# Neighbourhood attention: zeros by VectorE, the bias table behind the projections, values turned between the projections

**Profile.** The page is one execution under the profiler, slowest core; times in us unless marked ns, Lnnn a source line. Parts: engine busy times, 40 slices in busy tenths (PEclk is TensorE's granted clock), DMA queues, the critical chain, the costliest instruction groups (busy, mean ns, idle before and its releaser), DMA issues.

```text
span 2114.7 us, 30133 instructions; the slowest of 8 cores (2094.3 to 2114.7 us)
## 1 busy us (share of the span) xinstructions
PE 1873.1 (89%) x9752; PEld 917.4 (43%) x9932; DVE 867.9 (41%) x1518; ACT 836.0 (40%) x1668; POOL 250.3 (12%) x246
## 2 busy tenths in 40 slices
PE   5799877588999999999999987758889999999996
PEld 4344444344444444444444444434444444444443
DVE  4314999455442111311131387855456121122213
ACT  5237777365321101311123799964543110023202
POOL 0000223300011100110000022240000101011000
PEclk8899988699999999999999978858999999999998
DMA  7633001302056665657543300112203666565761
GB/s 201 136 76 41 2 1 21 109 1 41 1 62 78 80 83 68 109 71 95 75 111 70 40 1 2 21 33 77 41 1 43 87 80 81 69 100 82 125 82 80
DMA packets 183528, 136.40 MB, mean 65 GB/s; under 512 B 4432, under 2 KB 168528, under 8 KB 183376
## 3 DMA queue, kind: packets, MB, share of 16 engines
q0 software_dynamic: 165952, 89.14, 33.1%
q1 hardware_dynamic: 17424, 45.32, 6.8%
HBM read 198.29 MB, written 16.78 MB: 102 GB/s over the span
## 4 chain that ended last, share of the span: by engine, by line
PE 71%; ACT 8%; issue 6%; DMA 6%; DVE 5%; POOL 2%; SPq 1%; ACTq 0%; DVEq 0%; another core or an unknown queue 0%; POOLq 0%
PE ps L303 38%; PE ps L663 14%; PE ps L612 5%; PE ps L418 3%; ACT BIG L900 2%; DVE BIG L1201 2%; DMA WB<-w_gate_up 2%; PE ps L479 2%; DMA WB<-w_down 1%; PE ps L382 1%; ACT BIG L880 1%; PE ps L464 1%; PE ps L480 1%; DMA WB<-w_in 1%; PE ps L317 1%
## 5 line engine op out<-in xcount | busy, mean ns | idle before, releaser
L303 PE MATMUL ps<-hT,WB 128*128 128x512 bf16 x4377 | 1009.0, 389 | 50.8 <-POOL BIG L1373 22.2
L303 PEld LDWEIGHTS ps<-hT,WB 128*128 128x128 bf16 x4480 | 443.9, 100 | 585.4 <-issue 93.6
L939 ACT ACTIVATE BIG<-ps 128x512 f32<-128x512 f32 x176 | 104.4, 597 | 621.5 <-PE ps L303 621.5
L1263 DVE TENSOR_TENSOR BIG<-BIG,ps 128x512 bf16<-128x512 f32 x176 | 120.9, 687 | 460.7 <-PE ps L303 456.6
L663 PE MATMUL ps<-BIG,WB 128*128 128x512 bf16 x1380 | 303.1, 379 | 6.3 <-DMA WB<-w_down 2.6
L663 PEld LDWEIGHTS ps<-BIG,WB 128*128 128x128 bf16 x1408 | 137.5, 98 | 171.9 <-issue 6.7
L1308 POOL DMA_DIRECT2D WB<-w_gate_up x88 | 76.9, 878 | 730.0 <-PE ps L303 456.8
L1279 DVE TENSOR_TENSOR xT<-xT,ps 128x512 f32<-128x512 f32 x64 | 44.0, 688 | 265.4 <-PE ps L663 265.4
L700 ACT ACTIVATE BIG<-xT 128x512 bf16<-128x512 f32 x128 | 74.6, 623 | 114.7 <-DVE xT L1279 69.7
L612 PE MATMUL ps<-BIG,WB 128*128 128x512 bf16 x500 | 114.5, 387 | 6.0 <-DVE BIG L1095 5.4
L1324 POOL TENSOR_TENSOR BIG<-BIG 128x384 bf16<-128x384 f32 (+1 forms) x64 | 75.8, 1184 | 281.7 <-DVE BIG L1201 239.9
(11 more groups left out here) (119 smaller groups left out, 1726.7 us busy)
## 6 DMA issues: line engine op xcount, KB each, us to landing
WB<-w_gate_up POOLq DMA_DIRECT2D x88, 512.0 KB, 8.6
WB<-w_down POOLq DMA_DIRECT2D x16, 1408.0 KB, 11.8
WB<-w_in POOLq DMA_DIRECT2D x18, 512.0 KB, 7.5
BIG<-BIG SPq DMA_DIRECT2D x64, 129.8 KB, 2.4
BIG<-x SPq DMA_DIRECT2D x16, 512.0 KB, 6.3
spill<-xT SPq DMA_DIRECT2D x8, 1024.0 KB, 12.3
xT<-spill SPq DMA_DIRECT2D x8, 1024.0 KB, 12.9
out<-BIG SPq DMA_DIRECT2D x16, 512.0 KB, 3.0
```

The costliest lines, as they stand in the source:

```text
L303: last = e.matmul(bank[0:n, :], wap[:, kc, c0:c0 + n], hT[:, kc, blkslice(blk)], start=kc == 0, stop=kc == KC - 1)
L939: e.activation(out=SIL[gi % 2], in_=PS[(gi % 2) * 2][:], func=AF.Silu).then_inc(*tick("act_ffn", ("fsil", layer, gi)))
L1263: e.tensor_tensor(out=actT[:, j, b2 * 512:(b2 + 1) * 512], in0=SIL[gi % 2], in1=PS[(gi % 2) * 2 + 1][:], op=ALU.mult).then_inc(*tick("dve_ ...
```

**Starting point.**

| what | value |
|---|---|
| time, median of 3 runs | 2117.1 us (2116.57 to 2123.6) |
| the profiled execution's own time | 2116.28 us |
| its span, slowest core | 2114.7 us (cores from 2094.3 to 2114.7) |
| TensorE matmuls busy | 1873.1 us, 89% of the span |
| VectorE, ScalarE, GpSimd busy | 867.9, 836.0, 250.3 us |
| chain of work that ended last | PE 71%, ACT 8%, issue 6%, DMA 6%, DVE 5%, POOL 2% |

**Task.**

```python
h = _rmsnorm(x, mix_norm_g[l])
p = h @ w_in[l]
hq, hff, hfb, hi, hg, nq, nk, nv, ca, cg = jnp.split(p, split_idx, axis=-1)
y_hg = _hgrn2(hq, hff, hfb, hi, hg, lbs[l], hg_norm_g[l])
y_na = _neighbourhood_attention(nq, nk, nv, na_rpb[l])
...
# in _neighbourhood_attention, on key rows and columns gathered around each query
s = jnp.einsum('bhrjqd,bhrjkd->bhrjqk', qb, kg) * (NA_HEAD_DIM ** -0.5) + bias[None]
s = jnp.where(valid, s, NEG_INF)
p = jax.nn.softmax(s, axis=-1)
o = jnp.einsum('bhrjqk,bhrjkd->bhrjqd', p, vg)
```

**Patch.** The zeros of `Kbd` and `VTbd` are written by VectorE, and TensorE no longer waits for them: ScalarE and VectorE wait before their first copy of keys. The mask is added to the bias table after the first pair's projections. Three of the four turnings of a pair come between the projections, each after the next block's query projection; the fourth comes after the first two units of scores.

```diff
 pe_na
+            def turned(pr, kr8):
+                bankb = PS[3][:].bitcast(BF16)
+                e.wait_ge(*ev("navd", layer, pr, kr8))
+                e.wait_ge(*ev("nava", layer, pr, kr8))
+                if kr8 > 0 or pr > 0:
+                    e.wait_ge(*ev("navbd", layer, *((pr, kr8 - 1) if kr8 else (0, 3))))
+                for i8 in range(8):
+                    last = e.transpose(bankb[:, i8 * 128:(i8 + 1) * 128], VTbd[:, kr8 * 8 + i8, :], ident_b)
+                last.then_inc(*tick("pe_na", ("pvt", layer, pr, kr8)))
...
-            e.wait_ge(*ev("nazero", layer))
             e.wait_ge(*ev("wload", wi))
...
                     proj(e, PS[0], wq, blk, pr * 128).then_inc(*tick("pe_na", ("pq", layer, pr, blk)))
+                    if blk > 0:
+                        turned(pr, blk - 1)
...
-                for kr8 in range(4):
-                    (the same waits and eight transposes)
...
+                for u in range(2):
+                    scores(u)
+                turned(pr, 3)
+                scores(2)
                 for kr8 in (2, 3):
                     e.wait_ge(*ev("navbd", layer, pr, kr8))
-                for u in range(3):
-                    scores(u)
 act_na
-            e.wait_ge(*ev("nazero", layer))
+            e.wait_ge(*ev("dve_hg_end", layer))
...
                     e.copy(out=qT[:, blkslice(blk)], in_=PS[0][:]).then_inc(*tick("act_na", ("naq", layer, pr, blk)))
+                    if blk == 2:
+                        turned(1)
                     e.wait_ge(*ev("pk", layer, pr, blk))
+                    if pr == 0 and blk == 0:
+                        e.wait_ge(*ev("nazero", layer))
...
-                for kr8 in (1, 3):
-                    (copy of Vbd)
+                turned(3)
 dve_na
-            (mask added to the bias table)
+            e.wait_ge(*ev("pe_hg_end", layer))
+            e.wait_ge(*ev("dve_hg_end", layer))
+            e.wait_ge(*ev("hKTs", layer, NU - 1))
+            e.wait_ge(*ev("pool_hg_end", layer))
+            e.memset(SCR[:, 2048:6144], 0.0)
+            e.memset(VTbd_flat, 0.0).then_inc(*tick("dve_na", ("nazero", layer)))
...
                 for blk in range(4):
+                    if blk in (1, 3):
+                        turned(blk - 1)
...
-                for kr8 in (0, 2):
-                    (copy of Vbd)
...
                 if pr == 0:
+                    e.wait_ge(*ev("nab", layer))
+                    e.wait_ge(*ev("cng", layer))
+                    e.tensor_tensor(out=tblf3, in0=tblf3, in1=mk_ap(cng, 0, [[0, 30], [1, 64]]), op=ALU.add).then_inc(
+                        *tick("dve_na", ("tbl", layer)))
                     e.wait_ge(*ev("tbl", layer))
 pool_layer
-            (the waits for the recurrence)
-            e.memset(SCR[:, 2048:6144], 0.0)
-            e.memset(VTbd_flat, 0.0).then_inc(*tick("pool_na", ("nazero", layer)))
```

More of the change, by code:

```diff
@@ L801, in act_na, with turned @@
         def act_na(e, layer):
-            e.wait_ge(*ev("nazero", layer))
+            e.wait_ge(*ev("dve_hg_end", layer))
             for pr in range(2):
+                def turned(kr8):
+                    e.wait_ge(*ev("pvt", layer, pr, kr8))
+                    e.copy(out=Vbd[:, kr8 * 8:(kr8 + 1) * 8, :],
+                           in_=PS[3][:].bitcast(BF16).rearrange("p (r k) -> p r k", r=8)).then_inc(
+                        *tick("act_na", ("navbd", layer, pr, kr8)))
                 for blk in range(4):
@@ L1072, in dve_na, with turned @@
         def dve_na(e, layer):
[L1073 to L1076, removed]
+            e.wait_ge(*ev("pe_hg_end", layer))
[4 more added lines that the diff above has]
+            e.memset(VTbd_flat, 0.0).then_inc(*tick("dve_na", ("nazero", layer)))
             e.wait_ge(*ev("nazero", layer))
             for pr in range(2):
+                def turned(kr8):
+                    e.wait_ge(*ev("pvt", layer, pr, kr8))
+                    e.tensor_copy(out=Vbd[:, kr8 * 8:(kr8 + 1) * 8, :],
+                                  in_=PS[3][:].bitcast(BF16).rearrange("p (r k) -> p r k", r=8)).then_inc(
+                        *tick("dve_na", ("navbd", layer, pr, kr8)))
                 for blk in range(4):
+                    if blk in (1, 3):
+                        turned(blk - 1)
                     e.wait_ge(*ev("pk", layer, pr, blk))
@@ L1368, in pool_layer @@
             e.wait_ge(*ev("pe_hg_end", layer))
-            e.wait_ge(*ev("dve_hg_end", layer))
-            e.wait_ge(*ev("hKTs", layer, NU - 1))
-            e.wait_ge(*ev("pool_hg_end", layer))
-            e.memset(SCR[:, 2048:6144], 0.0)
-            e.memset(VTbd_flat, 0.0).then_inc(*tick("pool_na", ("nazero", layer)))
             wo = w_out_d[layer].rearrange("(kc p) n -> p kc n", p=128)
```

**Predicted.** TensorE was taken to bound the kernel, standing still at each layer's start and each pair's turnings. 3.5 + 2.8 + 3.0 + 1.4 made 10.7 us a layer, some 21 us in two: 2096 us, range 2084 to 2108.

**Outcome.** Change in run time: -1.3%.

The changed kernel takes 2092.98 us (median of 3 runs) against 2117.1 us: a ratio of 0.9873, with a 95% interval of 0.9834 to 0.9912, about 27 us or 1.3% faster (24 us between the two medians). (One of the three, 2356.59 us, had the cores of one die at a granted clock of 0.80 to 0.81 where the other had 0.94 to 0.95, and stands outside the ratio.) The execution profiled took 2089.39 us; its slowest core, core 4, has a span of 2087.9 us.

The account below looks back on a forecast made before the run.

Parts of the forecast that it names:

- The start: Start of each layer's attention: TensorE starts 7.2 us earlier, but waits for the value weights; gain 3 us layer 0, 4 layer 1.
- less if the clock falls in that new wait: First value projection's wait for its weights: the 3 and 4 us gain shrinks if TensorE's clock falls there; no size given.
- The price of three turnings between the projections: Between a pair's projections: three turnings at 0.61 us each cost about 1.9 us a pair.
- The gaps behind the projections: From a pair's last projection to its scores, 7.4 and 6.6 us: saves some 2.8 us first pair, 3.0 second.
- The clock: In the gaps behind each pair's projections: a clock that falls less saves about 0.7 us a pair.
- The table behind the projections: Behind the first pair's last projection: last copy (some 0.7 us) and table (2.16 us) precede the first bias, about 3 us.
- The feared way to a slower kernel: Projections: turnings break their stream, one pair's 96 matmuls run at half clock, some 20 us a layer, about 2136 us; slower 0.02.

**Why the prediction was right, and where its sizes were off.**

The kernel went from 2117.1 to 2092.98 us, and the main cause is that the turnings left the gap behind each pair's projections: with three turnings between the projections and the scores freed of the copies, and nothing else, the kernel before became 20 us faster (ratio 0.9905), while the zeros on VectorE and the late table alone made 5 us (0.9977). The order of the scores and the last turning gives nothing: with it undone in the changed kernel the attention stages took 119.9 and 118.0 us, with it 120.5 and 118.0.

- **The start**: the prediction said that of the 7.2 us which TensorE starts earlier only 3 us (layer 0) and 4 us (layer 1) remain, since the value weights land no earlier. The first value projection came 3.2 and 4.4 us earlier, TensorE stood 4.35 us for the weights on the slowest core, and with these weights loaded in the recurrence's last steps the wait was gone and the two stages lost another 5.2 us (238.5 to 233.3). Mechanism and size were right. So was the clause "less if the clock falls in that new wait": on the four cores of layer 0 where the weights came late, and on one of layer 1, the next projections ran at half clock for 2.6 to 3.4 us.
- **The price of three turnings between the projections**: forecast 1.9 us a pair from 0.61 us each. The twelve projections of the second pair took 1.34 us longer (from the first one's start to the last one's, 20.32 to 21.66 us), 0.45 us a turning: the next projection starts 0.45 us after the turning does, while the row of 0.61 us still runs.
- **The gaps behind the projections**: this is the term that was mis-sized. The prediction took the gap up to the scores (7.4 and 6.6 us), and left 3.0 and 2.5 us behind the last projection. Less the turnings' 1.9 us that makes 2.5 and 2.2 us; the sum used 2.8 and 3.0, which its own figures do not give. The length that counts reaches to the first outputs: 10.0 and 9.6 us in layer 0 (10.0 and 10.6 in layer 1) before, 4.8 and 4.2 after. Net of the turnings that is 3.9 us for the first pair (10.0 − 4.8 − 1.34) and 4.0 to 5.0 for the second. In layer 0 the last turning came 3.8 us sooner behind the projections (5.5 us before, 1.7 after), which net of 1.34 is 2.5 us, as the figures of the prediction gave it. What it left out comes behind the turning: from the end of its copy to the first outputs it was 2.34 us before, when scores, bias and exponential stood behind that copy, and is 1.35 us for the first pair and 0.79 for the second, since scores and bias run beside it. These shares are read from the traces; no run has the freed scores without the moved turnings.
- **The clock**: forecast 0.7 us a pair. Behind the first outputs the second pair's units became 1.9 us shorter in layer 0 and 1.1 us in layer 1; the first pair's 0.35 us longer in layer 0, 0.95 shorter in layer 1; together 1.6 and 2.0 us a layer against 1.4. In the kernel before, the granted clock was at half for 24 and 28 us of the two stages, at the start of the stage and from within the two gaps to some us behind them; after the change for 9 and 5 us.
- **The table behind the projections**, which the prediction let bound the first pair (about 3 us to the first bias): the first bias came at 3.6 us, but the table and ScalarE's copy of the last turning end at the same moment (432.81 us on the slowest core), so that with the table back ahead of the projections the first outputs came only 0.2 to 0.3 us earlier.

Summed, the forecast was 10.7 us a layer; the stages lost 12.0 and 15.5 us, 6 us more in both together. Of this the second pair's gap gave 3.0 us, the first pair's 2.1, the clock and the start less than 1 each; the half clock behind the wait for the weights took some back. All these errors lie on one side. The forecast time was 3 us too long by the medians, 6 by the stages and by the ratio. The feared way to a slower kernel, projections broken by the turnings and run at half clock, did not happen: the second pair's projections show no time at half clock on any core.

**What to carry to other kernels.**

A chain of short transposes and copies between two engines costs its whole length when it stands alone (the fourth turning came 5.5 us behind the last projection), and little when each link is put behind a projection that needs none of it (0.45 us a link). Before a wait is removed, look for the one that ends next: here the zeros hid a weight load that was issued 1.2 us ahead of them, so 7 us of earlier start were worth 3 to 4, and one DMA issue moved by some 12 us gave most of the rest (5.2 us in the two stages), until the zeros themselves were the next limit. To size a gap, measure it up to the first instruction that uses the last of its results (the first outputs, not the first scores).

**What the runs showed of the hardware.**

VectorE writes these zeros no faster than GpSimd did: rows of 3.47 us for 128x4096 bf16 against 3.50. Its two memset rows start 4.27 us apart (400.77 and 405.04), with 0.80 us between them that the profile shows as idle "issue", where GpSimd's start 3.45 us apart. Nothing of the kind follows the second: ScalarE's first copy of keys, which waits for it, starts at 408.60. So the pair was done 8.9 us after the recurrence's last write (399.64 to 408.51), not the 6.9 that the rows add up to. On this the Trainium skill has, in "VectorE: DVE Perf Modes", section "Zero memsets can be issued as uint32 (trn2)", that a memset takes one cycle per element whatever the dtype, and that zeros over 2-byte elements can be issued as 4-byte ones in half the elements. No run here settles either: a cycle of VectorE stands in none of these traces, in which an element took 1.04 ns from start to start and 0.85 ns by the row, and the 4-byte form was not tried.

The value weights took 10.6 us to land when they were issued within 2 us of the bias table and the reload of 4 times 1024 KB, and 5.7 us when issued some 13 us ahead of those; in the first case the landing differed between cores, so that the first value projection came 8.1 to 10.4 us after the recurrence's end in layer 0, and it was on the late cores that TensorE's next projections too began at half clock.
